# The last expert pair behind the loop without a next gather, and norms and first products by token tile

## What was changed

1. The loop over pairs runs 15 times. The last pair stands behind it as code of its own, without the next slots, the next gather, its copies and the staging copy of ACT; steps that are left out are counted by other instructions.
2. The first three late units are split earlier: their high parts no longer wait for all expert weights but for the ring slots that they overwrite. ACT splits units 0 and 1 between the copy of the last spread and that of the last result, beside the last down product. DVE splits unit 0, waits for the pool loads, scales the pool weights, and splits unit 1 before the residual behind the experts.
3. POOL issues the pool scale once the expert before the last has been used, and the pool weights and bias once the last pair's second scatter is done. The pool weights lie in area 2.
4. `layer_norm` of x_tok becomes `tile_norm(t, ...)` at all five places, with a root on POOL for each tile. The residuals are ordered by tile. The last four products of w2 are ordered by tile too, as is the pool product.
5. The gate product starts with the high by high matmuls of three units on tile 0, then their low parts, while tile 1 is still being normalised (`high_by_high`, `with_lows`). z0 moves ahead of qkv and is computed in the same manner.
6. The first tap of the convolution moves from DVE to ACT. The output is written in two transfers, one for each tile.

The diff, cut to its core:

```diff
@@ stream, split_unit
+                add_slab("z0", gdn_in, 3 * C)
                 add("qkv", slabs(gdn_in, range(0, 3 * C)))
-                add("z", slabs(gdn_in, range(3 * C, 4 * C)))
+                add_slab("z1", gdn_in, 3 * C + 1)
...
-                eng.wait_ge(w_used, PRE + NU * NE + max(i - SPLITS + 1, 0))
+                if i >= SPLITS:
+                    eng.wait_ge(w_used, PRE + NU * NE + i - SPLITS + 1)
+                else:
+                    top = RING2 + 2 * i + 2
+                    eng.wait_ge(w_used, PRE + NU * (NE - 1) + (top if top <= NGU else 0))
@@ experts
+            with nc.Fori(0, NE // EG - 1, engines=[eng.engine], head_slot=head) as g:
+                pair(g)
+            pair(NE // EG - 1)
@@ SP
-            sp.wait_ge(x_ready, 5 * NT)
-            sp.dma_start(out[0].rearrange("(t p) d -> p t d", p=P), x_tok).then_inc(out_done, 16)
+            for t in range(NT):
+                sp.wait_ge(x_ready, 4 * NT + t + 1)
+                sp.dma_start(out[0, t * P:(t + 1) * P, :], x_tok[:, t, :]).then_inc(out_done, 16)
@@ POOL
+            pool.wait_ge(w_used, PRE + NU * (NE - 1))
+            pool.dma_start(pool_scale_bc, A["pool_scale_2"][0:1, :].to_broadcast([P, D])).then_inc(pool_loads, 16)
+            pool.wait_ge(moe_pe, PE.base + NE // EG * PE.per - (len(PE_MAIN) - 1 - PE_MAIN.index("next_gathered")))
+            for dst, src in ((pool_w, A["pool_w_2"][0].rearrange("g (k p) d -> p g k d", p=P)),
...
@@ PE
+            pe.wait_ge(moe_act, AC.base + NE // EG * AC.per - 1)
+            p_features(0)
             pe.wait_ge(moe_act, AC.base + NE // EG * AC.per)
             scatter(spread_T, y_blk, last=True)
...
+                tile_features(gname, 0, NT * (1 + 2 * i))
+                for u in range(SPLITS):
+                    gate_high(u, 0)
+                for u in range(SPLITS - 1):
+                    gate_low(u, 0)
+                tile_features(gname, 1, NT * (1 + 2 * i))
+                for u in range(SPLITS):
+                    gate_high(u, 1)
+                gate_low(SPLITS - 1, 0)
+                for u in range(SPLITS):
+                    gate_low(u, 1)
+                for t in range(NT):
+                    gate_high(SPLITS, t)
+                    gate_low(SPLITS, t)
...
+                    for c, t in (((0, 0), (0, 1), (1, 0), (1, 1)) if kq < KQ - 1 else ((0, 0), (1, 0), (0, 1), (1, 1))):
...
+            tile_features("x4T", 0, NT * 2)
+            for h in range(2):
+                high_by_high("z0", G("z0", 0), 4, h, 0)
+            with_lows("z0", G("z0", 0), "x4T", 0, 0)
+            tile_features("x4T", 1, NT * 2)
...
@@ ACT
+                if stage_in and is_last_pair(w):
+                    late.below(2)
...
+                late.below(w0 + 3)
+                for t in range(NT):
+                    copy_high(f"xT_{i}", t)
@@ DVE
+            late.below(1)
+            dve.wait_ge(pool_loads, 48)
+            for k in range(2):
+                v.tensor_tensor(pool_w[:, :, k, :], pool_w[:, :, k, :], pool_scale_bc.rearrange("p (g d) -> p g d", g=4),
+                                ALU.mult).then_inc(scaled, 1)
+            late.below(2)
...
+                tile_norm(0, x_ready)
+                if i == 0:
+                    residual("pool_tok", 1, 1.0)
+                    x_low("xT_0", 0)
+                    late.below(w0 + 3)
+                    tile_norm(1, x_ready)
+                else:
+                    residual_half("gdn_out", 1, 1, ALPHA2)
+                    tile_norm(1, x_ready)
+                    late.below(w0 + 2)
+                    x_low("xT_1", 0)
+                x_low(f"xT_{i}", 1)
```

370 lines of the change are left out of this document (217 added, 153 removed).

## What the kernel has to compute

```
x = layer_norm(ALPHA1 * x + g2 * moe(h2))            # 32 experts, 4 of them per token
for i in (0, 1):
    mix = pool_mixer(x) if i == 0 else gated_deltanet(x)   # windowed means; or qkv, z, beta, decay
    x = layer_norm(ALPHA2 * x + mix)
    ff = square(relu(x @ w1[i])) @ w2[i]
    pe = sigmoid(x @ gate_w[i] + gate_b[i]) * (p[i] @ proj[i])
    x = layer_norm(ALPHA2 * x + ff + pe)
```

## Baseline

| | us |
|---|---|
| median of three executions | 2131.24 |
| profiled execution | 2133.9 |
| its span on the core | 2132.2 |
| PE busy | 1955.8 (92%) |
| DVE busy | 912.7 (43%) |
| ACT busy | 460.2 (22%) |
| POOL busy | 69.6 (3%) |
| mean granted clock of TensorE | 0.972 of full |

### Profiler output for the unedited kernel

The page is one execution under the profiler, slowest core; times in us unless marked ns, Lnnn a source line. Parts: engine busy times, 40 slices in busy tenths (PEclk is TensorE's granted clock), DMA queues, the critical chain, the costliest instruction groups (busy, mean ns, idle before and its releaser), DMA issues. The chain is left out here.

```text
span 2132.2 us, 28527 instructions
## 1 busy us (share of the span) xinstructions
PE 1955.8 (92%) x10917; PEld 1228.3 (58%) x10918; DVE 912.7 (43%) x1463; ACT 460.2 (22%) x533; POOL 69.6 (3%) x123
## 2 busy tenths in 40 slices
PE   4999896999999999999999999969997998989997
PEld 2859764433333333333333343349986997869986
DVE  3799544111111111111111121176555787876654
ACT  1223101000000000000000000024543443334541
POOL 2000002000000000000000000010000000020000
PEclk9999997999999999999999999979998999999999
DMA  9694834959999999899999895735555430045551
GB/s 360 240 324 151 303 119 166 416 205 422 422 421 422 421 423 421 332 422 422 422 422 422 338 418 228 319 125 184 180 196 173 154 128 1 1 153 189 188 193 64
DMA packets 143588, 581.37 MB, mean 273 GB/s; under 512 B 10504, under 2 KB 12536, under 8 KB 94265
## 3 DMA queue, kind: packets, MB, share of 16 engines
q1 hardware_dynamic: 136368, 564.43, 68.1%
q0 software_dynamic: 3040, 11.02, 1.5%
q10 hardware_dynamic: 4105, 4.86, 0.7%
HBM read 579.23 MB, written 1.05 MB: 272 GB/s over the span
## 5 line engine op out<-in xcount | busy, mean ns | idle before, releaser
L1167 PE MATMUL bank<-ring,area 128*64 128x512 f32 x2048 | 460.7, 598 | 28.2 <-DMA ring<-in_w_gu 27.8
L1167 PEld LDWEIGHTS bank<-ring,area 128*64 128x64 f32 x2048 | 144.2, 137 | 326.8 <-issue 237.2
L909 PE MATMUL bank<-area_r,ring_r 128*128 128x256 f32 x992 | 283.5, 286 | 9.3 <-DVE area_r L2056 7.1
L911 PE MATMUL bank<-area_r,ring_r 128*128 128x256 f32 x992 | 282.5, 285 | 0.0
L912 PE MATMUL bank<-area_r,ring_r 128*128 128x256 f32 x992 | 282.4, 285 | 0.0
L288 DVE TENSOR_TENSOR ring_r<-ring,ring_r 128x2048 fp32r<-128x2048 f32 x90 | 205.9, 2291 | 160.6 <-ACT ring_r L285 159.4
L2324 DVE TENSOR_SCALAR area<-bank 128x512 f32<-128x512 f32 x36 | 24.9, 691 | 541.3 <-PE bank L1167 541.3
L285 ACT ACTIVATE ring_r<-ring 128x2048 fp32r<-128x2048 f32 x92 | 175.8, 1912 | 191.5 <-PE bank L912 186.7
L909 PEld LDWEIGHTS bank<-area_r,ring_r 128*128 128x128 f32 x992 | 192.3, 194 | 11.7 <-DVE area_r L2056 7.3
L1205 PE MATMUL bank<-area 128*64 128x512 f32 x864 | 192.5, 594 | 0.5 <-DVE area L2338 0.5
L911 PEld LDWEIGHTS bank<-area_r,ring_r 128*128 128x128 f32 x992 | 192.4, 194 | 0.1
(11 more groups left out here) (332 smaller groups left out, 2053.2 us busy)
## 6 DMA issues: line engine op xcount, KB each, us to landing
ring<-in_w_gu SPq DMA_DIRECT2D x256, 1024.0 KB, 21.0
area<-in_w_dn SPq DMA_DIRECT2D x96, 1024.0 KB, 21.0
ring<-in_mlp_w SPq DMA_DIRECT2D x64, 1024.0 KB, 5.4
ring<-in_w_dn SPq DMA_DIRECT2D x32, 1024.0 KB, 19.4
ring<-in_w_in SPq DMA_DIRECT2D x24, 1024.0 KB, 6.3
ring<-in_gdn_w_in SPq DMA_DIRECT2D x16, 1024.0 KB, 5.5
area<-in_w_mod SPq DMA_DIRECT2D x12, 1024.0 KB, 8.7
ring<-in_w_mod SPq DMA_DIRECT2D x8, 1024.0 KB, 17.1
```

The source lines that it names most:

```text
L909: ins = mm(out_, a_[0], b_[0], start=start, stop=False)
L911: mm(out_, a_[0], b_[1], start=False, stop=False)
L1167: ins = mm(bk[hf * BLK:(hf + 1) * BLK, :], x(kt), block_u[:, c:c + BANK], start=False, stop=kt == ND - 1)
```

## Timing with the edit

Run time went down by 0.71%.

The changed kernel takes 2117.95 us (median of four runs, 2115.44 to 2118.88) beside 2132.37 us for the kernel before: a ratio of 0.9929 (95% interval 0.9913 to 0.9945). So it is 14 to 16 us faster. The forecast was 23 us less, 2108 us; the time lies inside the range of 2098 to 2121 us.

What follows compares the result with a forecast made beforehand. TensorE, busy for 92% of the span, was taken as the bound. Terms 1.3 + 12.1 + 7.4 - 1.1 + 3.6 = 23.3 us, against the median of 2131.24 us, gave 2108 us, range 2098 to 2121 us.

Steps and rivals of the forecast that it cites:

- Part 1: Last expert pair: leaving out the gather gives 2.8 us, new code costs 1.5; net gain 1.3 us (-4.2 to 2.8).
- nearer to zero, since nothing visible waits when the engines leave the loop today: Last pair: reason for setting the new code's cost at 1.5 us, between bounds of 0 and 7.0 us.
- slower by new-code stops: Last pair: six jumps over overflow bodies each stop an engine, 6.2 us a stop, giving 2143.6 us; chance 0.05.
- Part 2: Last down product to the end of the first gate: the new order gains 12.1 us (8 to 14).
- half eaten: First gate and ffn(0) to delta net: half of both gains lost to low clock or DVE; 2118 us, chance 0.17.
- the clock stays low: First gate and ffn(0) to delta net: scattered work keeps the clock low, halving gains; 2118 us, shared chance 0.17.
- Part 3: From ffn(0) to the delta net: tile norms and z0 ahead of qkv gain 7.4 us net (3.5 to 10).
- Theory A: Posed after measuring: the missing 6.4 us are one TensorE stop in new code and otherwise half clock elsewhere; no chance given.
- Part 4: Before ffn(1), at the second gate: loss of 1.1 us (-2.5 to +2), with a split ahead of the copy of x.
- the clock is full: Before ffn(1): products of p already hide the norm and the clock is full there; no size of its own.
- Rival B: Posed after measuring: the missing 6.4 us are waits that the change adds on DVE and ACT; no chance given.
- Part 5: The end: norm by tile ends 2.9 us earlier, half-size last transfer saves 0.7; gain 3.6 us (2.8 to 4.2).

Runs made afterwards that it cites:

- experiment 3: Kernel before with the last expert pair written behind the loop, without its gather and without its overflow code, jumps included; 2124.64 us in one run.
- experiment 2: Kernel before with the last expert pair written behind the loop and its gather left out; 2128.87 us against 2130.06 us.
- experiment 10: Changed kernel with ScalarE splits moved, low part before pool-load wait, 27 unread products, and one overflow test instead of three per last expert; 2112.16 us, ratio 0.9920.
- experiment 8: Changed kernel with DVE's low part of the second gate unit ahead of the wait for the pool loads; 2112.14 us, ratio 0.9895.
- Experiment 4: Changed kernel with z0 back behind the q, k, v products, tile norms kept; 2124.25 us.
- experiment 6: Changed kernel with 27 added products that nobody reads, ahead of the heads' transposes; 2114.68 us, ratio 0.9922.
- Experiment 7: Changed kernel with two ScalarE splits moved: the gate's third unit before the second ffn, and w1's first unit in both; 2106.99 us, ratio 0.9871.
- E28: Not a run but a profile marker: start of a TensorE product in expert 29 (counted from 0), the last ahead of the last pair, from which stretches are measured.

## Afterwards

### Why the prediction was right, and where it was off

The sign, the order of the parts and the two large terms hold, the first of them in part by luck. The sum was 6.4 us too high.

**Part 1, the last pair (1.3 forecast, 0.4 measured).** The mechanism was right on both sides and both terms were too small. Leaving the gather out gives 3.3 us, not 2.8 (experiment 3). New code costs 2.7 us in the changed kernel (72.11 less 69.45) and 4.6 in experiment 2, where half clock follows the stop; I took 1.5 within 0 to 7. The step that failed is "nearer to zero, since nothing visible waits when the engines leave the loop today". Leaving the loop does cost nothing: the first expert behind it shows no stop. The stop stands at the second, behind its skipped overflow code. I also had it that the trace of before doesn't show this price. It does, in the first pass of the loop, at the second expert:

```profile
394.31 0.62 PE L1156 MATMUL bank<-area,expert_sel 96*64 96x512 bf16 x4 [1.92 <-PEq L624]
```

TensorE stands 1.92 us there and its own queue is named; the wait that I took from the earlier trace rows names DVE. In later passes it stands at this product for 1.6 to 1.7 us behind each of the four overflow blocks that do run, and for at most 0.2 us elsewhere. In the profiles of the peeled kernels one stop for the pair was seen, not six, and it does not depend on the number of jumps (experiment 10), so the rival "slower by new-code stops" was right in its mechanism and wrong in its count. The rule that I quoted from the Trainium skill (Runtime: NRT & Kernel Launch, "Instruction fetch mechanics"), that a taken branch out of the fetched window stops for a fetch, agrees: without the jumps the stop is gone, and in the changed kernel two packets of queues named "instruction" (0.03 MB) fall into the 8 us around it, in experiment 3 none. What was left open there, whether the pass costs more than its gather gave, came out both ways: the peeled pair gives from 0.6 us gained to 1.3 us lost.

**Part 2, to the end of the first gate (12.1, 12.5 measured).** The steps of the new order came out one by one: residual at S + 10.4 (11.2 forecast), tile 0 ready at S + 17.6 (18.8), tile 1 at S + 25.0 (26.3), gate at S + 40.5 (42.1), end at about S + 66.0 (67.3), and then a wait of 1.1 us ahead of w1 that I hadn't seen. The added wait for the loads was 1.35 us, and experiment 8 shows that it is on the path, by 1.4 us at the residual. The old side of the sum rests on the one profile before, whose half clock three kernels with the same code didn't repeat; against them the gain is 8 to 10 us. Of the rival "half eaten", "the clock stays low" did not come: it was at full in the gate. TensorE does wait for DVE, for 4.83 us ahead of the second tile's pooling, but no longer than the forecast had it. No experiment takes the new order of this part back, so that its pieces make the gain rests on these steps, not on an edit.

**Part 3, x4T and z0 (7.4, 7.5 measured).** q starts 15.75 us behind w2 (15.6 forecast), the heads' transposes wait 3.14 us (4 forecast) for the chain that I named. Experiment 4 splits the gain of this part into z0's place (4.2) and the rest (3.9). The half clock behind that wait, charged with 0.7 us, came out as 0.6 (9.18 us from the transposes to decay, 8.58 before). In experiments 2 and 3, with the old code, w2's end to decay took 120.8 us and not 121.8, so the gain is 6.5 to 7.5 us.

**The delta net (0 forecast, -3.3 measured).** This is the step that is missing from my sum: that work which isn't touched keeps its time. The same instructions ran at 1.2 GHz in one kernel and at 2.4 GHz in another. With the same code there the stretch took 144.5 to 150.9 us, of which 4.6 us are the clock and the last 1.6, in experiment 6, a wait. Against the profile before, TensorE's busy time grew by 4.2 us and its idle time shrank by 0.9. Theory A is shown for this stretch. What selects the places of half clock is open. The three profiles of the changed kernel agree, and experiments 7 and 8, with edits outside the stretch, are 4.6 us below them; that looks like an effect of the edits. But among the profiles with z0 in its new place, the three with 144.5 to 145.0 us are also the three whose E28 starts last (1308.64 to 1310.63 us), and the six with 149.2 us or more start at 1308.47 or earlier, so it can as well be the execution. With z0 at its old place the stretch took 145.3 to 145.9 us at any start (1304.08 to 1308.14). Experiment 6 raised the clock ahead of the stretch and lost it again to a wait.

**Part 4, the second gate (-1.1 forecast, -3.9 measured).** The gate starts 11.5 us behind the end of out (13.0 before), 1.5 us earlier, with the split ahead of the copy of x as I had seen it (1.4 forecast). What the sum lacks is behind the start: half clock in the first twelve products (1.4 us), and w1's first unit late by 1.1 us. Experiment 7 gets 4.7 us back by moving two splits, since it shortens the forecast wait as well. The failed step is "the clock is full", taken from the profile before: a wait of 2.9 us at this place didn't cost the clock there, and one of 2.2 us did in the changed kernel's three profiles, though not in experiment 8. Rival B is right for the wait ahead of w1, theory A for the half clock; whether that comes is again not fixed by the wait alone.

**Part 5, the end (3.6, 3.9 measured).** The norm ends 5.5 us behind TensorE (5.25 forecast), and half the output lands in 2.6 us, 1.4 less than the whole and not 0.7.

### What to carry to other kernels

Leaving useless work out of a loop's last round by writing that round a second time is worth little if the copy has jumps over code that hasn't run: here they took back 2.7 to 4.6 us of 3.3. The price of such a jump can be read where the loop first passes it. A norm in single tiles, with a product that needs only the first tile put into the wait, was worth 12.5, 7.5 and 3.9 us between the two profiles. The new order's steps could be forecast within 1.6 us by adding DVE's rows; the old side needs more than one profile, since the same code gave 75.5 to 79.6 us. What couldn't is TensorE's clock in the rest of the kernel, 3 to 5 us either way; a forecast that is finer than this needs a range that says so, and a gain of this size in a single stretch should be read in that stretch of the profile, not in the total.

### What was not expected of the hardware

- Skipping overflow code that hadn't run stopped TensorE for 2.3 to 2.6 us, once 5.25 us, one time for two experts and not once a jump; with the code left out it did not stop. In the loop before, the first skip at the second expert took 1.9 us.
- Behind such a stop half clock followed in some profiles and in others it didn't. With the same code for the experts, the last expert's 64 gate and up products took 14.08 us in four profiles and 15.3 to 15.8 us in five, and E28 to S about 72.2 and 74.0 us.
- A wait of 2.19 us ahead of the second gate was followed by half clock in five profiles (twelve products in 4.3 to 4.5 us) and by full clock in one (3.00 us).
- Three profiles of one kernel agreed within 0.2 us in each stretch of the table, half clock included. Kernels with the same code in the delta net differed by 4.8 us there (144.54 to 149.29), and nearly all of it is the places of half clock.
- Ahead of E28 the same code ended between 1301.8 and 1310.6 us in fourteen profiles, of kernels whose work up to there is the same. Six runs of the changed kernel spread over 12 us, and a good part of that can lie there.
